# Index-head products in pairs of row groups, sums over heads eight at a time, in a hybrid attention and convolution layer

**Trace summary.** One profiled execution on the slowest core, in us unless ns is written; L12 is line 12 of the kernel. 1 busy time (PEld: TensorE's weight loads), 2 busy tenths in 40 slices (PEclk: granted clock), 3 DMA queues, 4 the chain that ended last, 5 costly groups with the idle time before them and its releaser, 6 DMA issues.

```text
span 979.4 us, 19296 instructions; the slowest of 8 cores (971.8 to 979.4 us)
## 1 busy us (share of the span) xinstructions
PE 899.8 (92%) x6878; PEld 515.1 (53%) x6878; DVE 529.9 (54%) x1379; ACT 507.1 (52%) x926; POOL 160.5 (16%) x273
## 2 busy tenths in 40 slices
PE   5589999999999999999999999967788999799998
PEld 2355554444457677666765555622234566444444
DVE  3387832268854443345532768697999994011121
ACT  2587842344547997300035555379898887600000
POOL 2046640011111112122000000010111112300000
PEclk9799999999999999999999999999999999899999
DMA  9979339963117769699742222040000006755453
GB/s 213 290 216 204 116 67 153 141 108 66 23 23 130 130 113 157 121 150 163 120 84 46 44 43 44 1 87 1 1 1 2 1 1 107 151 141 160 144 138 111
DMA packets 28734, 98.31 MB, mean 100 GB/s; under 512 B 7257, under 2 KB 9313, under 8 KB 22881
## 3 DMA queue, kind: packets, MB, share of 16 engines
q0 software_dynamic: 9792, 59.05, 36.0%
q1 hardware_dynamic: 18850, 38.02, 13.1%
HBM read 145.22 MB, written 10.81 MB: 159 GB/s over the span
## 4 chain that ended last, share of the span: by engine, by line
PE 72%; ACT 12%; DMA 7%; issue 4%; DVE 4%; POOL 1%; SPq 0%; ACTq 0%; DVEq 0%; POOLq 0%
PE psum L1013 27%; PE psum L1186 12%; PE psum L878 9%; PE psum L926 4%; ACT t L1767 4%; DMA t<-w_kv 3%; PE psum L854 3%; PE psum L940 2%; PE psum L942 2%; DMA t<-xall 2%; PE psum L976 2%; PE psum L907 2%; ACT t L1769 2%; DMA t<-t 1%; PE psum L1084 1%
## 5 line engine op out<-in xcount | busy, mean ns | idle before, releaser
L1013 PE MATMUL psum<-t,t 128*128 128x384 bf16 (+1 forms) x1920 | 301.4, 312 | 0.0
L1013 PEld LDWEIGHTS psum<-t,t 128*128 128x128 bf16 x1920 | 184.0, 98 | 97.9 <-issue 5.2
L1767 ACT ACTIVATE t<-psum 128x1024 bf16<-128x1024 f32 x140 | 138.9, 1029 | 62.0 <-PE psum L926 61.7
L1456 DVE TENSOR_SCALAR_CACHE_REDUCE t<-t,t 128x512 bf16<-128x512 f32 (+6 forms) x98 | 151.4, 1545 | 3.0
L878 PE MATMUL psum<-t,t 128*128 128x512 bf16 x576 | 130.0, 379 | 0.0
L1186 PE MATMUL psum<-t,t 128*128 128x512 bf16 x512 | 113.4, 384 | 0.0
L926 PE MATMUL psum<-t,t 128*128 128x512 bf16 (+1 forms) x304 | 85.8, 373 | 24.5 <-ACT t L1767 15.7
L1620 DVE TENSOR_TENSOR t<-psum,t 128x512 f32<-128x512 f32 (+1 forms) x36 | 22.8, 634 | 133.6 <-PE psum L1186 130.0
L878 PEld LDWEIGHTS psum<-t,t 128*128 128x128 bf16 x576 | 54.5, 98 | 59.7
L854 PE MATMUL psum<-t,t 128*128 128x512 bf16 x272 | 75.8, 398 | 7.6 <-DMA t<-w_kv 7.6
L1186 PEld LDWEIGHTS psum<-t,t 128*128 128x128 bf16 x512 | 50.5, 99 | 61.3 <-issue 3.0
(11 more groups left out here) (211 smaller groups left out, 1142.5 us busy)
## 6 DMA issues: line engine op xcount, KB each, us to landing
t<-w_f POOLq DMA_DIRECT2D x20, 1024.0 KB, 10.3
t<-xall SPq DMA_DIRECT2D x17, 1024.0 KB, 16.9
t<-w_q POOLq DMA_DIRECT2D x4, 2048.0 KB, 17.2
t<-w_out POOLq DMA_DIRECT2D x4, 2048.0 KB, 16.5
t<-xall SPq DMA_DIRECT2D x32, 256.0 KB, 4.6
y_own<-t SPq DMA_DIRECT2D x32, 256.0 KB, 3.2
t<-w_kv POOLq DMA_DIRECT2D x4, 592.0 KB, 22.4
v_own<-t SPq DMA_DIRECT2D x8, 128.0 KB, 4.3
```

Source lines behind the costliest of these rows:

```text
L1013: ins = pe.matmul(ps[bk][:, 0:nn], lhsT=Wf[l % NF][:, kt, sub * 128:(sub + 1) * 128], rhs=xnT_own[:, kt, c0:c0 + nn], start=kt == 0, stop= ...
L1456: chain(v.tensor_scalar(out=jb[:, 0:nk], in0=IS[p][:, 0:nk], scalar1=bis[:, 6:7], scalar2=None, op0=ALU.is_ge, op1=ALU.add, accum_out=bis[ ...
L1767: ac.activation(out=Rh[ORD[i] % 4], in_=PP[i % 2], func=AF.Relu)._wait_ge(s_qk, ORD[i] + 1).then_inc(s_rl, 1)
```

**Timings so far.**

| | before |
|---|---|
| time, median of 3 runs | 978.77 us (978.45 to 1063.44) |
| profiled execution: time, span of the slowest core | 980.98 us, 979.4 us |
| spans of the eight cores | 971.8 to 979.4 us |
| granted TensorE clock, mean of a core | 0.978 to 0.988 |
| busy PE, PE weight load, DVE, ACT, POOL | 899.8, 515.1, 529.9, 507.1, 160.5 us |
| DMA | 98.31 MB, mean 100 GB/s |

**Reference program.**

```python
def index_scores(qi, wi, ki, q_pos, k_pos):
    dots = jnp.einsum("bthd,bld->bthl", qi.astype(jnp.float32), ki.astype(jnp.float32))
    s = jnp.einsum("bth,bthl->btl", wi.astype(jnp.float32), jax.nn.relu(dots))
    return jnp.where(k_pos[None, None, :] <= q_pos[None, :, None], s, -jnp.inf)
...
def prompt_sparse_attention(q, k, v, qi, ki, wi):
...
        sc = index_scores(qib, wib, ki, tb, k_pos)
        _, idx = lax.top_k(sc, topk)
        valid = idx <= tb[None, :, None]
        return sparse_attend(qb, take_rows(k, idx), take_rows(v, idx), valid)
```

**Modification.** The products of a pair of index heads have 64 rows each, without the zero half: one in rows 0 to 63, the other in rows 64 to 127, and they write different banks (columns 0 to 511 and 512 to 1023 of PP). A pair is now the same head position in both halves, so the heads of one item belong to two different sums of four. Both sums wait until every fourth pair (every second item for 256 keys) and are then issued together, eight matmuls. The products and sums keep their number. Rh has five buffers instead of four; where a buffer is used again soon, the Relu waits for the sums that read it (semaphore s_hs, which takes the place of s_dgm and counts pairs of sums). The fifth buffer is made room for by cutting tA and tB from 512 to 384 columns and moving small tiles. The diff, without the declarations of semaphores and two waits that only change their name:

```diff
@@ -203,8 +203,8 @@
...
     CV = R6.sb([128, 8, 128], F32)
-    tA = [R6.sb([128, 512], F32) for _ in range(2)]
-    tB = [R6.sb([128, 512], F32) for _ in range(2)]
+    tA = [R6.sb([128, 384], F32) for _ in range(2)]
+    tB = [R6.sb([128, 384], F32) for _ in range(2)]
 
@@ -224,21 +224,23 @@
...
     sm5 = alloc_at(o_B + 16384 + 2112, [128, 64], F32)
+    R6 = Region(o_tq + 15360)
     Wbc = R6.sb([128, 64], F32)
     dg4 = R6.sb([128, 8], F32)
     cm4 = R6.sb([128, 4], F32)
     Pn = R6.sb([128, 2, 16], BF16)
     Pm = R6.sb([128, 2, 16], BF16)
-    Zp = R6.sb([128, 2, 32], F32)
-    att = R6.sb([128, 128], F32)
     idx16 = R6.sb([128, 16], I32)
     idx4 = R6.sb([128, 4], I32)
     ptb = R6.sb([128, 1], I32)
-
     Q64 = R6.sb([128, 2, 4, 8, 2], BF16)
+    assert R6.o <= o_tq + 16384
+    R6 = Region(o_tq + 16384)
+    Zp = R6.sb([128, 2, 32], F32)
+    att = R6.sb([128, 128], F32)
     I4 = R6.sb([128, 32], BF16)
     W2 = att.rearrange("p (h x) -> p h x", h=4)
-
+    Rh4 = R6.sb([128, 1024], BF16)
 
@@ -259,6 +261,7 @@
...
     Rh.append(R2.sb([128, 1024], BF16))
+    Rh.append(Rh4)
     IS1 = R2.sb([128, 512], F32)
@@ -411,6 +414,20 @@
...
     NHI = sum(1 for it in ITEMS if it[0] == "heads")
+
+    def ends_sums(it):
+        per = 16 // it[2] // 2
+        return it[0] == "heads" and (it[1] % 16 // it[2]) % per == per - 1
+
+    SUMS = []
+    for i_, it_ in enumerate(ITEMS):
+        if it_[0] == "heads":
+            SUMS.append(None)
+            if ends_sums(it_):
+                n_s = sum(1 for x_ in ITEMS[:i_] if x_[0] == "heads" and ends_sums(x_))
+                for o_ in range(len(SUMS)):
+                    if SUMS[o_] is None:
+                        SUMS[o_] = (n_s + 1, i_)
 
@@ -764,7 +781,7 @@
...
                     g.wait_ge(d_wr, 256)
-                g.wait_ge(s_dgm, chunk_base[p - 1])
+                g.wait_ge(s_hs, 2 * chunk_base[p - 1])
                 g.tensor_tensor(out=Dg[p % 2].rearrange("p (q c) t -> p q c t", q=4),
@@ -906,8 +923,8 @@
...
                                     start=c4 == 0, stop=c4 == 3 and not has_mask, tile_position=(0, 32 * q))
-                if c4 == 3:
-                    ins.then_inc(s_dgm, 1)
+                if c4 % 2 == 1:
+                    ins.then_inc(s_hs, 1)
 
@@ -921,10 +938,13 @@
...
                     p, k0, ncol, _ = idx_chunks[it[1] // 16]
-                    for e in range(it[2]):
-                        c4, q = (it[1] % 16 + e) // 4, (it[1] % 16 + e) % 4
-                        ins = pe.matmul(dst[:, e * ncol:(e + 1) * ncol], lhsT=QIT[:, c4 // 2, TORD[p], q, :],
-                                        rhs=KIT[:, c4 % 2, k0:k0 + ncol], start=True, stop=True)
+                    k = it[1] % 16 // it[2]
+                    for x in range(it[2] // 2):
+                        a, q = (k // 4, k % 4) if it[2] == 2 else (k // 2, 2 * (k % 2) + x)
+                        for e in range(2):
+                            ins = pe.matmul(dst[:, 512 * e + x * ncol:512 * e + (x + 1) * ncol], lhsT=QIT[64 * e:64 * e + 64, a, TORD[p], q, :],
+                                            rhs=KIT[64 * e:64 * e + 64, e, k0:k0 + ncol], start=True, stop=True,
+                                            tile_position=(64 * e, 0))
                     ins.then_inc(s_qk, 1)
@@ -948,11 +968,14 @@
...
                     pe.wait_ge(s_rl, ORD[i] + 1)
-                    c = it[1] % 16
-                    if it[2] == 4:
-                        quad_sums(n, c // 4, [Rh[ORD[i] % 4][:, q * ncol:(q + 1) * ncol] for q in range(4)])
-                    elif c % 4 == 2:
-                        quad_sums(n, c // 4, [Rh[(ORD[i] - 1 + q // 2) % 4][:, (q % 2) * ncol:(q % 2 + 1) * ncol] for q in range(4)])
+                    if ends_sums(it):
+                        a = it[1] % 16 // 8
+                        for e in range(2):
+                            if it[2] == 2:
+                                cols = [Rh[(ORD[i] - 3 + q) % 5][:, 512 * e:512 * e + 512] for q in range(4)]
+                            else:
+                                cols = [Rh[(ORD[i] - 1 + q // 2) % 5][:, 512 * e + 256 * (q % 2):512 * e + 256 * (q % 2) + 256] for q in range(4)]
+                            quad_sums(n, 2 * a + e, cols)
                     if ends_chunk(it) and has_mask:
@@ -1764,7 +1787,9 @@
...
                     if ITEMS[i][0] == "heads":
-                        ac.activation(out=Rh[ORD[i] % 4], in_=PP[i % 2], func=AF.Relu)._wait_ge(s_qk, ORD[i] + 1).then_inc(s_rl, 1)
+                        if ORD[i] >= 5 and SUMS[ORD[i] - 5][1] + 2 >= i:
+                            ac.wait_ge(s_hs, SUMS[ORD[i] - 5][0])
+                        ac.activation(out=Rh[ORD[i] % 5], in_=PP[i % 2], func=AF.Relu)._wait_ge(s_qk, ORD[i] + 1).then_inc(s_rl, 1)
                     else:
```

More of the change, by code:

```diff
@@ L539, in build_program @@
         d_cvo = sem("d_cvo")
-        s_ap, s_dg, s_dgv, s_qk, s_rl, s_dgm, s_cm, s_isev, s_b, s_nb, s_s, s_ex, s_pv, s_ep, s_mul, s_mix, s_tt, s_te, s_wt = [
-            sem("s_" + n) for n in ("ap", "dg", "dgv", "qk", "rl", "dgm", "cm", "isev", "b", "nb", "s", "ex", "pv",
-                                    "ep", "mul", "mix", "tt", "te", "wt")]
+        s_ap, s_dg, s_dgv, s_qk, s_rl, s_cm, s_isev, s_b, s_nb, s_s, s_ex, s_pv, s_ep, s_mul, s_mix, s_tt, s_te, s_wt, s_hs = [
+            sem("s_" + n) for n in ("ap", "dg", "dgv", "qk", "rl", "cm", "isev", "b", "nb", "s", "ex", "pv",
+                                    "ep", "mul", "mix", "tt", "te", "wt", "hs")]
         s_sp, s_ix, s_sd1, s_wb, s_ttr, s_tev, s_sdb, s_sch, s_sia, s_bp, s_bm, s_bc = [
@@ L809, in _ @@
                 if p == 5:
-                    g.wait_ge(s_dgm, len(idx_chunks))
+                    g.wait_ge(s_hs, 2 * len(idx_chunks))
                     g.wait_ge(s_nb, 3)
@@ L1751, in chunk_act @@
                 else:
-                    ac.wait_ge(s_dgm, n + 1)
+                    ac.wait_ge(s_hs, 2 * (n + 1))
                 ac.activation(out=IS[p][:, k0:k0 + ncol], in_=ps[1][:, 0:ncol], func=AF.Copy).then_inc(s_isev, 1)
```

**Effect.** Run time stayed within half a per cent, up by 0.38%.

The changed kernel takes 983.36 us (median of 14 runs) against 979.56 us before: a ratio of 1.0038, 95% interval 1.0028 to 1.0048. It is slower by 3.8 us, where 963 us was forecast. In a few executions, as in that of 1025.97 us of the changed kernel, the cores of one die ran at a lower granted clock and longer; the ratios leave them out.

What follows compares the result with a forecast made beforehand. TensorE was taken to bound the first stage, mostly ScalarE's Relu the second. Savings of 10 us and net 7 us made 17, less 1 for the edges: 963 us, range 954 to 972.

Steps and rivals of the forecast that it cites:

- the two products of a pair overlap: Index-head pairs: products in different row groups overlap as four sums in column groups do, the second starting a little late.
- The saving of 0.19 us an item: Both stages: overlapping a pair's two products saves 0.19 us of TensorE's time per index-head item.
- the cost of the change of form: Pairs and sums: fewer changes between tile forms may offset a small start-up cost; no separate time was charged.
- The first stage's 10 us: Items between gate projections, TensorE without a gap: all the saving is on the path, 54 x 0.19 = 10 us.
- no more than an offset: Sums over heads: their number stays, and fewer changes between tile forms may offset a small start-up cost.
- Only its wait for the products can shrink, 20.4 us between 605 and 800: Second stage: the path is mostly ScalarE's Relu, so only its 20.4 us of waits for products can shrink.
- some 45 waits less 0.19 us: Second stage: some 45 Relu waits for products each shrink by 0.19 us, about 9 us saved.
- The Relu's wait for sums: Second stage: once in four items Relu waits for eight sums before reusing a buffer, 22 x 0.1 = 2 us lost.
- the strongest way to a slower kernel: Second stage: less busy TensorE falls to half clock, 43 us more, about 1012 us; slower had a chance of 0.03.
- behind the last product: From 775 us, attention items bound by TensorE and the output projection: unchanged.

**Why the prediction was wrong.**

The prediction was 963 us, within 954 to 972; measured were 983.36 us, a ratio of 1.0038 to the kernel before. Its working has two stages: the first, from the first product of index heads to the last matmul of the gate projections, where TensorE has no gap, and the second, from there to the last product. The main cause of the outcome is TensorE's clock in the second stage, where index-head items alternate with attention and ScalarE, fuller than TensorE, sets the pace: the products in pairs leave TensorE less work between its waits for the Relu, and the granted clock fell from 0.96 and 0.91 (640 to 680 and 680 to 720 us) to 0.57 and 0.79. Some 50 us of that stage ran at half clock instead of 3 to 17, and it took 142.8 us instead of 134.0 (medians of eight cores). With 66 matmuls of zeros put in where TensorE waits, and besides them only a wait for the bank that they write, the time at half clock was 7 to 14 us, the stage 134.1 us and the kernel 972.8 us beside 978.0 us for the kernel before, run alongside it, 0.5% faster than before the change. The clock also stayed up with the products put back to all rows, and with each pair of the second stage issued twice (3 to 14 us at half clock in both), so it is the amount of work and not its form that decides here. What it costs is ScalarE's waits: they rose from 15.8 to 24.0 us in the second stage and were 15.4 with the zeros (medians), and the stage less these waits was 118 to 119 us in all three. The Trainium skill (TensorE: Matmul & The Clock Gate, Part 1, "What's actually happening") calls the throttled state the default, which activity releases; the run with zeros agrees (6.8 us at half clock instead of 51.2, medians).

Point by point:

- That the two products of a pair overlap was right: most start 3 to 6 ns apart, and take 0.39 us together instead of 0.59.
- The saving of 0.19 us an item was the term mis-sized in the first stage, where TensorE has no gap. A pair among gate matmuls costs 0.418 us instead of 0.432: each change between the 128-row form and the pairs' costs about 0.10 us, on both sides of the pair. The prediction had taken the full overlap and put the cost of the change of form at next to nothing. With each pair issued twice the second one added only 0.216 us, so the rest is the change of form and not a poor overlap.
- The first stage's 10 us became 4.5. Of these 2.9 came from the sums in eights (with the products put back to all rows the stage took 134.4 us instead of 137.3), for which the prediction counted no more than an offset: eight sums cost 0.545 us behind a pair, four 0.425, and there are half as many bursts. The pairs gave 1.7, most of it where the eight sums follow them: 0.110 us at each of 13 such places, for a burst that comes behind a pair of products with all rows costs 0.64 us.
- "Only its wait for the products can shrink, 20.4 us between 605 and 800" read a row over the wrong stretch. 13.3 of those 20.4 us lie in 605 to 640 us, where ScalarE idles because the items stand far apart between gate matmuls. In 640 to 775 us there are 7.1 us of such waits, 3.3 of them one wait; so even at full clock the second stage had not 9 us to give. The sum itself, "some 45 waits less 0.19 us", has no 45 waits behind it: the 20.4 us are 15 waits, 8 of them in 605 to 640 us and 7 in 640 to 775, and 7 x 0.19 is 1.3 us. Pairs were worth 3.3 us there with the clock kept: 134.1 us with pairs and zeros, 137.4 with products of all rows, both with 6.8 us at half clock (medians). This is more than the 1.3, as ScalarE's waits taken together fell from 18.5 to 15.4 us.
- The Relu's wait for sums was forecast at 2 us. With products of all rows and the sums in eights, the clock kept, the Relu waited 2.4 us for sums and the copy of finished chunks 3.2 instead of 1.5; the stage took 137.4 us instead of 134.0, which used up what the sums gave earlier (ratio 1.0002). That these waits are its cause is read from the trace; no run took them alone away.
- The step that turned the outcome is that the clock was put at nothing in the sum and in the range. The prediction named a lost clock as the strongest way to a slower kernel, with 43 us, and gave "slower" a chance of 0.03, but had no case of a clock lost in part. It cost about 8.7 us, 142.8 less 134.1. The price assumed half clock throughout and TensorE as the bound; 51 us were at half clock, and ScalarE bounds the stage, so that a microsecond at half clock cost about 0.2 us (8.7 over 44, the median's 51.2 less 6.8 with the zeros). The Trainium skill (TensorE: Matmul & The Clock Gate, "HAM oscillation — how this bites in real kernels") counts half of the throttled time as the penalty, which would be an estimate of 22 us for these 44; here the measured 8.7 decides.

The ledger: first stage -4.5 us; second stage +8.8, which is +3.4 for the sums in eights, -3.3 for the pairs and +8.7 for the clock; behind the last product -0.6 (202.7 us instead of 203.3), where the prediction rightly expected next to nothing. That is +3.7 in sum; measured were +3.8.

**What to carry to other kernels.**

Where TensorE waits for another engine, its idle time is not free to enlarge: look at the granted clock of the stretch first, above all when it is already below 1 there, and if a change thins TensorE's work, try it with matmuls of zeros in its waits. Packing two small matmuls side by side saves their overlap less the change of form on both sides, 0.20 us here against 0.22 saved, so pack long runs of one form, not single pairs among full matmuls. And read a wait over the stretch in which the term is used: a total over two stages put 13 of 20 us in the wrong one.

**What was not expected of the hardware.**

A kernel with 66 matmuls that compute nothing was 0.9% faster than the same kernel without them (ratios to the kernel before 0.9952 and 1.0038). Eight sums in column groups behind a pair of products in row groups cost 0.545 us, behind products with all rows 0.641. Four sums more cost 0.216 us (0.641 less 0.425), so the eight have 0.11 us beyond their own 0.432 behind a pair and 0.21 behind products with all rows: every change of form costs about 0.10 us, that from row groups to column groups too.

In the kernel before, the eight cores differ in the same way: 3.4 us at half clock in the second stage went with 133.2 to 133.8 us, 6.8 with 134.2, 10.2 with 135.9, 17.1 with 137.8. That is some 0.3 us for a microsecond at half clock, more than the 0.2 above; no run separates the clock from what else may differ between these cores.
